# Second query tile of the first block's sparse attention: logits in a buffer of its own, softmax placed ahead of the first tile's turns

**Profiler page.** The page is one execution under the profiler, slowest core; times in us unless marked ns, Lnnn a source line. Parts: engine busy times, 40 slices in busy tenths (PEclk is TensorE's granted clock), DMA queues, the critical chain, the costliest instruction groups (busy, mean ns, idle before and its releaser), DMA issues. The chain is left out here.

```text
span 2569.4 us, 34176 instructions
## 1 busy us (share of the span) xinstructions
PE 2309.4 (90%) x12904; PEld 1742.4 (68%) x12904; DVE 839.0 (33%) x1879; ACT 528.8 (21%) x1186; POOL 54.4 (2%) x28
## 2 busy tenths in 40 slices
PE   7899878886999888989699999999999989999998
PEld 6666755454775765545476777878877667787887
DVE  3374232223456324222325333211122542321112
ACT  2222321112312421110322422010012233201000
POOL 0120000000021000000000000000000000000000
PEclk9899969998999987898899999999999999999999
DMA  6221319997321043999744034433344404343433
GB/s 219 77 84 34 148 50 376 421 422 261 105 84 63 13 196 131 401 422 418 264 132 139 33 132 117 146 132 131 131 152 131 142 2 163 98 164 111 152 131 115
DMA packets 165154, 426.44 MB, mean 166 GB/s; under 512 B 40409, under 2 KB 54294, under 8 KB 140454
## 3 DMA queue, kind: packets, MB, share of 16 engines
q1 hardware_dynamic: 165030, 424.80, 45.0%
HBM read 419.06 MB, written 1.05 MB: 164 GB/s over the span
## 5 line engine op out<-in xcount | busy, mean ns | idle before, releaser
L1973 PE MATMUL bank<-hT,W 128*128 128x256 f32 (+1 forms) x1440 | 328.5, 383 | 9.2 <-ACT b_gates L2115 5.9
L1973 PEld LDWEIGHTS bank<-hT,W 128*128 128x128 f32 (+1 forms) x1440 | 266.7, 189 | 56.4 <-issue 16.9
L253 PE MATMUL bank<-hT,W 128*128 128x272 f32 x928 | 239.3, 416 | 16.5 <-issue 12.0
L2961 PE MATMUL bank<-hT,W 128*128 128x256 f32 x1024 | 230.1, 386 | 13.8 <-issue 7.0
L2978 PE MATMUL bank<-u_hid,W 128*128 128x256 f32 x1024 | 225.1, 380 | 6.3 <-issue 6.3
L2961 PEld LDWEIGHTS bank<-hT,W 128*128 128x128 f32 x1024 | 196.5, 193 | 47.1 <-issue 20.0
L253 PEld LDWEIGHTS bank<-hT,W 128*128 128x128 f32 x928 | 185.6, 203 | 60.9 <-issue 20.9
L2978 PEld LDWEIGHTS bank<-u_hid,W 128*128 128x128 f32 x1024 | 193.2, 190 | 38.2 <-issue 12.6
L1343 PE MATMUL bank<-e_sel,rowsH 128*128 128x128 f32 (+1 forms) x768 | 158.3, 342 | 17.9 <-DVEq L1460 10.1
L1364 PE MATMUL bank<-W,e_hs 128*32 128x256 f32 x2048 | 131.1, 413 | 33.0 <-DMA W<-in_w 25.1
L1343 PEld LDWEIGHTS bank<-e_sel,rowsH 128*128 128x128 f32 (+1 forms) x768 | 120.7, 215 | 58.3 <-issue 24.7
(11 more groups left out here) (539 smaller groups left out, 2858.9 us busy)
## 6 DMA issues: line engine op xcount, KB each, us to landing
W<-in_w SPq DMA_DIRECT2D x128, 1024.0 KB, 16.6
W<-in_w_in SPq DMA_DIRECT2D x41, 2048.0 KB, 8.2
e_Wd<-in_w SPq DMA_DIRECT2D x64, 1024.0 KB, 11.1
W<-in_w_up SPq DMA_DIRECT2D x16, 2048.0 KB, 9.0
W<-in_w_down SPq DMA_DIRECT2D x16, 2048.0 KB, 8.0
W<-in_w_out SPq DMA_DIRECT2D x8, 2048.0 KB, 8.0
W<-in_mem_w_kv SPq DMA_DIRECT2D x6, 2048.0 KB, 10.7
W<-in_cmp_w SPq DMA_DIRECT2D x4, 2048.0 KB, 8.2
```

The lines of the kernel that those rows point to most:

```text
L253: mm = nc.tensor.matmul(bank[:, 0:T], w[:, k, c0:c0 + P], m.hT[:, k, :], **st)
L1973: mm = nc.tensor.matmul(o[0:n, 0:S2], w[:, k, a:a + n], m.hT[:, k, :], start=(k == 0), stop=(k == KT - 1))
L2961: mm = nc.tensor.matmul(ps[j][:, 0:S2], w[:, k, j * P:(j + 1) * P], m.hT[:, k, :], start=(k == 0), stop=(k == KT - 1))
```

**Timings so far.**

| what | before |
| --- | --- |
| median of 3 runs | 2579.13 us (2570.46 to 2585.86) |
| the profiled execution, its own time | 2571.18 us |
| its span in the trace | 2569.4 us |
| PE / PEld busy | 2309.4 us (90%) / 1742.4 us (68%) |
| DVE / ACT / POOL busy | 839.0 / 528.8 / 54.4 us |

**Computes.**

```python
# 272 tokens; 8 heads of width 64; each query keeps the 64 keys of highest score
logits = jnp.einsum('bqhd,bqkhd->bhqk', qb, k_sel) * SA_DH ** -0.5
logits = jnp.where(valid[:, None], logits, -jnp.inf)
p = jax.nn.softmax(logits, axis=-1)
out = jnp.einsum('bhqk,bqkhd->bqhd', p, v_sel)
...
o_dn = deltanet_group(dq, dk, dv, dz, db, da, ...)     # chunked recurrence with a state
o_sa = dsa_group(sq, sk, sv, iq, ik, iw, ...)
mix = jnp.concatenate([o_dn, o_sa], axis=-1) @ w_out[l]
```

**Modification.** The second long tile gets its own logits buffer, maxima and sums, and each engine's stream of the sparse attention is split in three (ranking, first tile, second tile), merged by nominal time. The second tile's logits move from nominal 155 to 126, its turns from 178 to 157; the first tile's turns stay at 136.5. Its odd turns use bank 4 in place of bank 0; bank 4 is a delta-rule bank, so the turns wait for the delta rule's first two chunks, and the delta rule's closing norms wait for the last turn's eviction. The delta rule's third chunk moves from nominal 104 to 98. The diff, cut to its core:

```diff
-DELTA_START = (62.0, 73.0, 104.0)
+DELTA_START = (62.0, 73.0, 98.0)
...
         pe.wait_ge(S["d_state"], 3)
+        pe.wait_ge(S["s_pT_sb"], 4 + 2 * 4)
...
-ATTEND_START = {1: 113.5, 2: 155.0}
+ATTEND_START = {1: 113.5, 2: 126.0}
+TURN_START = (136.5, 157.0)
...
-    mx = sb("s_mx", [P, NH])
-    den = sb("s_den", [P, NH])
+    maxima = sb("s_mx", [P, 2, NH])
+    sums = sb("s_den", [P, 2, NH])
...
-    lg = room[:, 0:at].rearrange("p (h t) -> p h t", h=NH)
+    logits = [room[:, 0:at].rearrange("p (h t) -> p h t", h=NH), sb("s_logits", [P, NH, T])]
...
-        return ps[0] if a and h % 2 else ps[6]
+        return ps[4] if a and h % 2 else ps[6]
...
-        return ATTEND_START[a + 1] + 23 + 4.4 * p
+        return TURN_START[a] + 4.4 * p
...
-        return 1.0 if a else 0.5
+        return 0.5
 
     def on_tensor(pe):
+        yield from together([rank_on_tensor(pe), attend_on_tensor(pe, 1), attend_on_tensor(pe, 2)])
...
-                elif h == 0:
-                    pe.wait_ge(S["s_pT_sb"], turned(0, 3))
-                    pe.wait_ge(S["s_out"], 1)
+            elif h == 0:
+                pe.wait_ge(S["s_short_in"], 1)
...
                 pe.wait_ge(S["s_short_prob"], 1)
+            pe.wait_ge(S["s_logit_sb"], 2 * NH)
...
-                    if a and p == 0 and x:
-                        pe.wait_ge(S["proj_by_act"], 12 + 13 + 3 + 4)
+                if a and p == 0:
                     pe.wait_ge(S["s_pT_sb"], turned(0, 3))
+                    pe.wait_ge(S["d_oT"], 2)
+                    pe.wait_ge(S["d_state"], 2)
...
+            if a and p == 0:
+                pe.wait_ge(S["s_out"], 1)
```

More of the change, by code:

```diff
@@ L708, in turn_time, with rank_on_tensor @@
     def turn_time(a, p):
-        return ATTEND_START[a + 1] + 23 + 4.4 * p
+        return TURN_START[a] + 4.4 * p
     def pace(a):
-        return 1.0 if a else 0.5
+        return 0.5
     def on_tensor(pe):
+        yield from together([rank_on_tensor(pe), attend_on_tensor(pe, 1), attend_on_tensor(pe, 2)])
+    def rank_on_tensor(pe):
         for c in (1, 2):
@@ L730, in on_tensor @@
                                      start=True, stop=True).then_inc(S["s_idx"], 1)
[L731 to L741, removed]
-                elif h == 0:
-                    pe.wait_ge(S["s_pT_sb"], turned(0, 3))
-                    pe.wait_ge(S["s_out"], 1)
-                else:
-                    pe.wait_ge(S["s_logit_sb"], q)
-                for x in range(2):
[L748 to L773, removed]
-                    if a and p == 0 and x:
-                        pe.wait_ge(S["proj_by_act"], 12 + 13 + 3 + 4)
[L776 to L803, removed]
@@ new lines, in attend_on_tensor, with turn, values @@
+    def attend_on_tensor(pe, c):
+        t0, n = TILES[c]
+        ns = t0 + n
+        at = ATTEND_START[c]
+        a = c - 1
+        for h in range(0, NH, 2):
+            q = a * NH + h
+            yield at + pace(a) * h
+            if q == 0:
+                pe.wait_ge(S["rope_out"], 4)
+                pe.wait_ge(S["s_rel"], 2 * NH)
+            elif h == 0:
+                pe.wait_ge(S["s_short_in"], 1)
+            else:
+                pe.wait_ge(S["s_logit_sb"], q)
+            for x in range(2):
+                nc.tensor.matmul(ps[6 + x][0:n, 0:ns], m.sqT[half(x), h // 2, t0:t0 + n], m.skT[half(x), h // 2, 0:ns],
+                                 start=True, stop=True).then_inc(S["s_logit"], 1)
+        if a == 0:
+            yield at + 9.5
+            pe.wait_ge(S["s_logit_sb"], NH)
+            for h in range(NH):
+                mm = nc.tensor.matmul(ps[6 + h % 2][0:M, h // 2 * M:h // 2 * M + M], m.sqT[half(h), h // 2, 0:M], m.skT[half(h), h // 2, 0:M], start=True, stop=True)
+            mm.then_inc(S["s_short_logit"], 1)
+            yield at + 17
+            pe.wait_ge(S["s_short_prob"], 1)
+            pe.wait_ge(S["s_logit_sb"], 2 * NH)
+            for h in range(NH):
+                mm = nc.tensor.transpose(ps[6][0:M, M * h:M * h + M], short[:, 0, h, :], m.ident[0:M, 0:M])
+            mm.then_inc(S["s_short_pT"], 1)
+            yield at + 19
+            pe.wait_ge(S["proj_by_act"], 12 + 13 + 1)
+            pe.wait_ge(S["s_short_pT_sb"], 1)
+            for h in range(NH):
+                mm = nc.tensor.matmul(ps[7][half(h), h // 2 * M:h // 2 * M + M], m.sv[0:M, 0, h * 64:(h + 1) * 64], short[:, 1, h, :], start=True, stop=True)
+            mm.then_inc(S["s_short_pv"], 1)
+        def turn(p):
+            for x in range(2):
+                if p == 0 and x == 0:
+                    pe.wait_ge(S["s_prob"], a + 1)
+                if p and (a or x == 0):
+                    pe.wait_ge(S["s_pT_sb"], turned(a, p - 1) - (1 - x) * a)
+                if a and p == 0:
+                    pe.wait_ge(S["s_pT_sb"], turned(0, 3))
+                    pe.wait_ge(S["d_oT"], 2)
+                    pe.wait_ge(S["d_state"], 2)
+                for j in range(c + 1):
+                    s0, w = TILES[j]
+                    col = (j if a else 2 * j + x) * P
+                    mm = nc.tensor.transpose(turn_bank(a, x)[0:w, col:col + n], logits[a][0:n, 2 * p + x, s0:s0 + w], m.ident[0:n, 0:n])
+                if a or x:
+                    mm.then_inc(S["s_pT"], 1)
+        def values(p):
+            if a == 0 and p == 0:
+                pe.wait_ge(S["proj_by_act"], 12 + 13 + 3)
+                pe.wait_ge(S["s_short_out"], 1)
+            if a and p == 0:
+                pe.wait_ge(S["s_out"], 1)
+            pe.wait_ge(S["s_pT_sb"], turned(a, p))
+            for j in range(c + 1):
+                w = TILES[j][1]
+                for x in range(2):
+                    h = 2 * p + x
+                    mm = nc.tensor.matmul(ps[7][half(x), p * P:p * P + n], m.sv[0:w, j, h * 64:(h + 1) * 64],
+                                          pT[0:w, x + 2 * (p % 2), j, 0:n], start=(j == 0), stop=(j == c))
+            mm.then_inc(S["s_pv"], 1)
+        for p in range(NH // 2):
+            yield turn_time(a, p)
+            turn(p)
+            if p:
+                yield turn_time(a, p) + 0.5
+                values(p - 1)
+        yield turn_time(a, NH // 2)
+        values(NH // 2 - 1)
@@ L805, in on_scalar, with rank_on_scalar @@
     def on_scalar(act):
+        yield from together([rank_on_scalar(act), attend_on_scalar(act, 1), attend_on_scalar(act, 2)])
+    def rank_on_scalar(act):
         for c in (1, 2):
@@ L815, in on_scalar @@
                 nc.scalar.activation(rel[0:n, h % 2, 0:ns], ps[6 + h % 2][0:n, 0:ns], ACT.Relu, scale=0.125).then_inc(S["s_rel"], 1)
[L816 to L820, removed]
-            if a == 0:
[L822 to L855, removed]
-                                         ACT.Copy).then_inc(S["s_pT_sb"], 1)
-                else:
-                    for x in range(2):
-                        act.wait_ge(S["s_pT"], turned(a, p) - 1 + x)
-                        nc.scalar.activation(pT[:, x + 2 * (p % 2), :, 0:n], turn_bank(a, x)[:, 0:3 * P].rearrange("p (j t) -> p j t", j=3)[:, :, 0:n],
-                                             ACT.Copy).then_inc(S["s_pT_sb"], 1)
-            yield at + 42
-            act.wait_ge(S["s_pv"], 4 * a + 4)
-            nc.scalar.activation(m.mixT[:, 4:8, t0:t0 + n], ps[7][:, :].rearrange("p (h t) -> p h t", h=4)[:, :, 0:n], ACT.Copy).then_inc(S["s_out"], 1)
@@ new lines, in attend_on_scalar @@
+    def attend_on_scalar(act, c):
+        t0, n = TILES[c]
+        ns = t0 + n
+        at = ATTEND_START[c]
+        a = c - 1
+        lg, mx, den = logits[a], maxima[:, a, :], sums[:, a, :]
+        if a == 0:
+            for h in range(NH):
+                yield at + pace(a) * h + 0.3
+                act.wait_ge(S["s_logit"], h + 1)
+                i = nc.scalar.activation(lg[0:n, h, 0:ns], ps[6 + h % 2][0:n, 0:ns], ACT.Copy, scale=0.125)
+                i.then_inc(S["s_logit_sb"], 1)
+        yield at + 11
+        act.wait_ge(S["s_max"], a + 1)
+        for h in range(NH):
+            yield at + 11 + 0.75 * h
+            nc.scalar.activation(lg[0:n, h, 0:ns], lg[0:n, h, 0:ns], ACT.Exp, bias=mx[0:n, h:h + 1],
+                                 accum_out=den[0:n, h:h + 1])
+            if a == 0 and h == 4:
+                act.wait_ge(S["s_short_in"], 1)
+                nc.scalar.activation(short[:, 0, :, :], short[:, 0, :, :], ACT.Exp).then_inc(S["s_short_exp"], 1)
+        act.drain().then_inc(S["s_exp"], 1)
+        yield at + 18
+        act.wait_ge(S["s_den"], a + 1)
+        for h in range(NH):
+            yield at + 18 + 0.5 * h
+            nc.scalar.activation(lg[0:n, h, 0:ns], lg[0:n, h, 0:ns], ACT.Copy, scale=den[0:n, h:h + 1])
+            if a == 0 and h == 1:
+                act.wait_ge(S["s_short_pT"], 1)
+                nc.scalar.activation(short[:, 1, :, :], ps[6][0:M, 0:NH * M].rearrange("s (h t) -> s h t", h=NH), ACT.Copy).then_inc(S["s_short_pT_sb"], 1)
+            if a == 0 and h == 6:
+                act.wait_ge(S["s_short_pv"], 1)
```

(117 more changed lines are left out.)

**Effect.** New time over old: 1.0079, so slower.

The changed kernel took 2601.13 us (median of 5 runs, 2597.27 to 2606.06) beside 2583.7 us for the kernel before in the same measurements: a ratio of 1.0079, 95% interval 1.0061 to 1.0097. It is slower, by about 20 us by that ratio (17.4 us by the two medians).

A forecast was written before the change was run, and what follows sets the result against it. TensorE was taken as the limit, with only idle time and clock to win. Per layer 11.5 us won at most, less 4.3, less 4, plus 1, is 4 us; two layers give about 8 us: 2571 us, range 2557 to 2583.

The forecast's parts named there:

- TensorE is the limit and its work stays the same: Where the change acts, TensorE bounds the time; nothing is removed from its work, only the order changes.
- The 1.5 us a layer that it hoped for from the lowered clock: TensorE's lowered clock: an estimated 1.5 us a layer to win, 0.83 and 0.95 in the first and third stretch.
- The tail stays, and about 4.3 us of work that filled it now delays it: After the third chunk's last products: the delta rule's chain stays; about 4.3 us of TensorE's work moves ahead, delaying it.
- Up to 11.5 us a layer of idle time and lowered clock can be won, less 4 us of new waits at the second tile's logits: TensorE, three stretches: about 10 us idle plus 1.5 us clock to win; 4 us allowed for waits on VectorE.
- the 10.2 that it counted as won: TensorE's idle time per layer in three stretches up to the third chunk's last products: 3.75, 1.30 and 5.17 us.
- The third chunk's earlier start: Third delta chunk moved from nominal 104 to 98; the prediction gave this no term of its own.
- ScalarE loses about 1 us of evictions in the tail: After the third chunk's last products: ScalarE has an estimated 1 us less of evictions, counted as 1 us won per layer.
- The way to the other side: Packed softmax delays third chunk's levels on ScalarE and VectorE, TensorE waits: 4 us lost a layer, 2587 us; slower 0.12.

**Why the prediction was wrong.**

About 8 us faster was forecast, 2571 us; measured were 2601 us beside 2584 us, a ratio of 1.0079 (1.0061 to 1.0097).

The main cause: TensorE's fixed order got longer waits, and its work left the one stretch where it cost nothing. Two places are meant in what follows. The stage is read from the second delta chunk's first level to the first product with `w_out`; the tail is its last part, from the end of the third chunk's last products. In the first layer TensorE is busy in the stage for 125.3 us (124.7 before), and idle for 27.1 us instead of 17.8. Of these 9.4 us more, 4.0 are in the tail and 5.3 ahead of it. Ahead of it most of the growth is at the delta chunks' levels that wait for VectorE: 6.70 us instead of 2.18. With VectorE's ranking rounds alone moved behind the third chunk's preparation the kernel took 1.0021 (1.0008 to 1.0033) of the time before instead of 1.0079.

- *TensorE is the limit and its work stays the same.* Right, by the busy times just given. The 1.5 us a layer that it hoped for from the lowered clock did not come: the clock was 0.94 ahead of the tail and 0.85 in it, where it had been 0.95 and 0.94.
- *The tail stays, and about 4.3 us of work that filled it now delays it.* Right: the tail took 11.1 us (11.3 before), with TensorE busy for 2.07 us in it instead of 6.33. With the turns put back behind, and only the logits and softmax early, the kernel took 1.0033 (1.0016 to 1.0050) of the time before instead of 1.0069 (1.0044 to 1.0095) with both early (third chunk at its old place in both): about half of that loss. This run also put back the turns' old bank and its waits; in the changed kernel's trace TensorE waits at no turn of the second tile, so the place of the turns is the likelier reason, which is argued and not shown apart.
- *Up to 11.5 us a layer of idle time and lowered clock can be won, less 4 us of new waits at the second tile's logits.* This is the step that failed. It took every idle microsecond as one that other work could fill. In an order fixed beforehand only those close that get work put in front of them whose data are ready. Idle time ahead of the tail went from 12.8 to 18.1 us, where the forecast comes to 6.6 (12.8, less the 10.2 that it counted as won, plus 4 of new waits). Between the forecast of 4 us won and the 10.0 us lost in this layer lie 14 us; these 11.5 are most of it, the clock is another 1.5. At the logits themselves the waits were within what it allowed, 3.86 us instead of 3.44; they stood elsewhere. With the early logits and softmax alone, and the chunk at its old place, idle time ahead of the tail was 19.0 us: 4.7 us of waits at the logits and 2.3 us at the first tile's turns, whose evictions stood behind ScalarE's early exponentials.
- *The third chunk's earlier start* was put at nothing, without a reason. With it, TensorE waits 5.15 + 1.55 us ahead of the second value projection, for two causes in one queue: the chunk's copy stands behind ranking rounds in VectorE's order, and the chunk's products on VectorE fall into GpSimd's time, where two of them took 4.4 us longer together. The start alone cost the kernel before little (1.0016, 0.9999 to 1.0032), and putting it back alone won nothing clear of noise (1.0069, 1.0044 to 1.0095, instead of 1.0079). In the changed kernel most of the loss can be had back all the same by the ranking's place, as said above. So the parts don't add up one by one; a wait costs where TensorE's next work stands on the way to the stage's end.
- *ScalarE loses about 1 us of evictions in the tail.* Mostly too much: the tail shortened by 0.2 us in the first layer and 0.7 us in the second.
- *The way to the other side* was the packed softmax holding up the third chunk's levels on ScalarE and VectorE, at 4 us a layer, with a chance of 0.12. The time came out on that side, but for the most part by another way: a level held by ScalarE waited 1.82 us instead of 1.08, while VectorE's hold on the levels, 6.70 us, was the ranking and the slow products and not the softmax, and the tail came on top.

What stays open: the two gains, by the ranking's place (1.0079 to 1.0021) and by the late turns (1.0069 to 1.0033), come to more than the loss, and no kernel with both was run. With the ranking moved the two stages are 8.7 us shorter in the profiles, while the ratios say about 15 us; single executions don't show where the rest is. And no run parts the ranking's share of the 5.15 us from that of the slow products.

**What to carry to other kernels.**

Where engines run a fixed merged order, idle time of the busiest engine is not a stock to draw on: for each wait ask which work the new order puts ahead of it, and whether that work's data are ready by the trace. Work that fills a chain's wait at the end of a stage costs little there; here 4.3 us of it, moved ahead of that chain, left 4.0 us more idle time behind, so leave such work where it is. A shift of a few nominal units on one stream has to be followed through every engine's order: here it was the ranking rounds on VectorE, and products slowed beside GpSimd, that TensorE then waited for.

**What the runs showed of the hardware.**

Two products on VectorE with both inputs in SBUF took 2.97 and 2.77 us where the same two took 0.68 and 0.69 us in the kernel before. They fell into the time of GpSimd's rotary products; POOL's timeline of the changed kernel:

```profile
179.77 2.49 POOL L322 TENSOR_TENSOR xT<-xT,k_sin 128x1088 f32<-128x1088 f32 x1 [24.19 <-DMA xT<-skT]
182.22 2.93 POOL L323 TENSOR_TENSOR skT<-skT,k_cos 128x1088 f32<-128x1088 f32 x1
185.30 2.75 POOL L325 TENSOR_TENSOR skT<-skT,xT 128x1088 f32<-128x1088 f32 x1
```

The product at 180.60 us, with one input from a PSUM bank (L621), took its usual 0.69 us in the same time. The Trainium skill, "SBUF — State Buffer", section "Who interferes with whom", says that a tensor-tensor operation of VectorE with both inputs in SBUF contends with GpSimd's reads; this trace agrees with it, at about 2.2 us for each of the two. It came with the third chunk's earlier start: in all three kernels with the chunk at nominal 98 the two products took 2.96 to 2.97 and 2.77 to 2.78 us, in all three with it at 104 they came behind GpSimd's products and took 0.68 to 0.69 us. With the ranking moved later they were as slow and TensorE's wait was gone, so they lengthened VectorE's queue here but did not by themselves set the wait.
